# Moving the chunk products of an SSD scan from a shared PSUM bank to the bank of the transposes

## The diff under test

The products of all four chunks go to bank 5, as `cb0` to `cb3` in its fixed order; the semaphores `e_cb` and `e_cbm` and the waits on them go. The third chunk's product and its mask move one step later. ScalarE's copies of keys and of three of the four inputs out of bank 5 move one step later, and are issued in `scan_hi`, behind what ScalarE does there for the current group in the same or the earlier step. GpSimd's `first_buffers` (three memsets and two DMA issues for the attention that follows) moves from the second chunk of the last group to that group's start.

```diff
--- before.py
+++ after.py
@@ -98,7 +98,8 @@
 
 def fifth_bank_uses():
 
-    at = {"B": -16, "x0": -4, "x1": -2, "x2": 0, "x3": 2, "meta": 3, "cb0": 6, "back0": 19, "back1": 22, "back2": 29, "back3": 36}
+    at = {"B": -16, "x0": -4, "x1": -2, "x2": 0, "x3": 2, "meta": 3, "cb0": 6, "cb1": 13, "back0": 19, "cb2": 21, "back1": 22,
+          "cb3": 27, "back2": 29, "back3": 36}
     return {key: n for n, (_, key) in enumerate(sorted((STEP * g + t, (name, g)) for g in range(SG) for name, t in at.items()))}
 
 DIFF = [(w, f) for f in range(4) for w in ("dk", "dq", "dv")] + [("do", f) for f in range(4)]
@@ -391,7 +392,6 @@
         d_dtT, d_dtc = sem("d_dtT"), sem("d_dtc")
         h_full, h_hi, g_full, g_hi = sem("h_full"), sem("h_hi"), sem("g_full"), sem("g_hi")
         o_post, s_round, m_gs = sem("o_post"), sem("s_round"), sem("m_gs")
-        e_cb, e_cbm = sem("e_cb"), sem("e_cbm")
         d_wd, x_out, x_back, c5_done, c5_free, c_xm, e_off = (sem(x) for x in ("d_wd", "x_out", "x_back", "c5_done", "c5_free", "c_xm", "e_off"))
         e_hi, m_full, m_hi, b_yhi = (sem(x) for x in ("e_hi", "m_full", "m_hi", "b_yhi"))
         f_ylo = sem("f_ylo")
@@ -1286,7 +1286,6 @@
                 pe.wait_ge(p_xds, 4 * g + 1)
                 if g:
                     pe.wait_ge(e_h, 4 * g)
-                    pe.wait_ge(e_cbm, 3 * g)
                 nc.tensor.matmul(bank[4], Brow[g % 2][0:META, 3, :], xds[0:META, :], start=True, stop=True).then_inc(e_st, 1)
 
             def segments(n):
@@ -1304,13 +1303,8 @@
 
                 c = CTt[g % 2][:, i * P:(i + 1) * P]
                 pe.wait_ge(c_out, 6 * g + 2)
-                keys = BT[g % 2][:, META + i * P:META + (i + 1) * P]
-                if i == 0:
-                    fifth_free("cb0", g)
-                    nc.tensor.matmul(bank[5][:, 0:P], keys, c, start=True, stop=True).then_inc(c5_done, 1)
-                    return
-                pe.wait_ge(e_h, 4 * g + i + 1)
-                nc.tensor.matmul(bank[4][:, 0:P], keys, c, start=True, stop=True).then_inc(e_cb, 1)
+                fifth_free(f"cb{i}", g)
+                nc.tensor.matmul(bank[5][:, 0:P], BT[g % 2][:, META + i * P:META + (i + 1) * P], c, start=True, stop=True).then_inc(c5_done, 1)
 
             def old_state(g, i):
 
@@ -1324,8 +1318,6 @@
 
                 pe.wait_ge(p_xds, 4 * g + i + 2)
                 pe.wait_ge(e_h, 4 * g + i + 1)
-                if i:
-                    pe.wait_ge(e_cbm, 3 * g + i)
                 nc.tensor.matmul(bank[4], Brow[g % 2][:, i, :], xds[:, :], start=True, stop=True).then_inc(e_st, 1)
 
             def outputs(g, i):
@@ -1361,7 +1353,7 @@
                 for i in range(NT):
                     if o == 4 + 7 * i:
                         segments(4 * g + i)
-                    if o == 6 + 7 * i:
+                    if o == (6, 13, 21, 27)[i]:
                         products(g, i)
                     if o == 8 + 7 * i:
                         old_state(g, i)
@@ -1976,7 +1968,7 @@
                     nc.scalar.activation(xm[:, k6 - 2, :], cacc[:, i % 2, 0:META], ACT.Copy).then_inc(c_xm, 1)
                 elif k6 == 0:
                     if g >= 2:
-                        act.wait_ge(e_cb, 3 * (g - 1))
+                        act.wait_ge(c5_done, fifth("cb3", g - 2) + 1)
                     nc.scalar.activation(BT[g % 2][:], cacc[:, 0, :], ACT.Silu, bias=bias).then_inc(c_out, 1)
                 else:
                     if g >= 2:
@@ -2050,8 +2042,10 @@
 
             def scan_hi(g, o):
 
-                if o == 3:
-                    input_rows(g, 3)
+                if o == -15:
+                    key_rows(g)
+                if o in (-3, -1, 1, 3):
+                    input_rows(g, (o + 3) // 2)
                 for i in range(NT):
                     if o == 12 + 7 * i:
                         row_norm(4 * g + i)
@@ -2166,11 +2160,6 @@
                 for q, o in groups_at(g, t):
                     if o in (5, 12, 19, 26):
                         decay_exp(4 * q + (o - 5) // 7)
-                for q, o in groups_at(g, t):
-                    if o == -16:
-                        key_rows(q)
-                    if o in (-4, -2, 0):
-                        input_rows(q, (o + 4) // 2)
                 for q, o in groups_at(g, t):
                     scan_hi(q, o)
                 if (g, t) == (3, 11):
@@ -2744,16 +2733,10 @@
 
             def decayed(g, i):
 
-                n = 4 * g + i
-                if i == 0:
-                    k = fifth("cb0", g)
-                    dve.wait_ge(c5_done, k + 1)
-                    nc.vector.tensor_tensor(CBm[:], bank[5][:, 0:P], upper, ALU.mult).then_inc(c5_free, 1)
-                    dve.wait_ge(c5_free, k + 1)
-                else:
-                    dve.wait_ge(e_cb, 3 * g + i)
-                    nc.vector.tensor_tensor(CBm[:], bank[4][:, 0:P], upper, ALU.mult).then_inc(e_cbm, 1)
-                    dve.wait_ge(e_cbm, 3 * g + i)
+                n, k = 4 * g + i, fifth(f"cb{i}", g)
+                dve.wait_ge(c5_done, k + 1)
+                nc.vector.tensor_tensor(CBm[:], bank[5][:, 0:P], upper, ALU.mult).then_inc(c5_free, 1)
+                dve.wait_ge(c5_free, k + 1)
                 dve.wait_ge(e_exp, n + 1)
                 nc.vector.tensor_tensor(Mt[:], Mt[:], CBm[:].unsqueeze(1).broadcast_to([P, 8, P]), ALU.mult).then_inc(e_m, 1)
 
@@ -2801,7 +2784,7 @@
                 if o == 7:
                     first_state(g)
                 for i in range(NT):
-                    if o == 7 + 7 * i:
+                    if o == (7, 14, 22, 28)[i]:
                         decayed(g, i)
                     if o == 10 + 7 * i and i < 3:
                         next_state(g, i)
@@ -3115,6 +3098,9 @@
                 if g:
                     gated(4 * g - 1)
                 pool.wait_ge(c5_free, fifth("meta", g) + 1)
+                if g == 3:
+                    pool.wait_ge(e_gated, 12)
+                    first_buffers()
                 if g:
                     pool.wait_ge(e_st, 4 * g)
                     pool.wait_ge(e_y, 4 * g)
@@ -3150,8 +3136,6 @@
                             .then_inc(p_h, 1)
                         decays(i + 1)
                         gated(n)
-                    if n == 13:
-                        first_buffers()
             gated(15)
 
             pool.wait_ge(nB_done, n_after(("ps", 3, 1))[1])
```

## The program it belongs to

```python
seg = a_cs[..., :, None] - a_cs[..., None, :]
decay = jnp.exp(jnp.where(causal, seg, -jnp.inf))
cb = jnp.einsum("bclgn,bcsgn->bcgls", cm, bm)
y_diag = jnp.einsum("bcgls,bcgrls,bcsgrp->bclgrp", cb, decay, xdt)
decay_states = jnp.exp(a_cs[..., -1:] - a_cs)
states = jnp.einsum("bclgn,bcgrl,bclgrp->bcgrpn", bm, decay_states, xdt)
...
y_off = jnp.einsum("bclgn,bcgrpn,bcgrl->bclgrp", cm, h_in, jnp.exp(a_cs))
return (y_diag + y_off).reshape(Bsz, Lp, H, P)
```

## Where the time went without the edit

| | |
|---|---|
| time, median of 3 runs | 2563.28 us (2563.24 to 2575.16) |
| the profiled execution: time, span | 2575.16 us, 2573.1 us |
| mean granted TensorE clock | 0.972 |
| TensorE busy, share of the span | 2427.1 us, 94% |
| VectorE, ScalarE, GpSimd busy | 1287.7, 872.4, 386.4 us (50%, 34%, 15%) |
| TensorE busy from 1700 to 2000 us, in the scan | 98.21, 98.24 and 98.84 us of each 100 |

### One profiled run, no edit

How to read it: one execution, slowest core, us unless ns; L and a number is a source line. 1 busy time by engine, 2 the same in 40 slices (tenths; PEclk the granted TensorE clock), 3 DMA queues, 4 the chain that set the end, 5 groups by cost and what they waited for, 6 DMA issues and landing times.

```text
span 2573.1 us, 34466 instructions
## 1 busy us (share of the span) xinstructions
PE 2427.1 (94%) x14270; PEld 2027.5 (79%) x14270; DVE 1287.7 (50%) x2067; ACT 872.4 (34%) x1455; POOL 386.4 (15%) x311
## 2 busy tenths in 40 slices
PE   7799999999988999998999998999999999999997
PEld 3588888888877777665888886988988878877777
DVE  1485544453545777774333335365665444444332
ACT  2142111111214444543222224454545344345321
POOL 0240000000012544501000001143334300000000
PEclk9899999999999999998999998999999999999998
DMA  9833332331431111112333332221222121111222
GB/s 320 244 88 99 99 115 79 103 115 51 126 119 50 50 34 34 50 33 66 98 93 93 94 98 82 66 64 58 63 80 66 50 74 59 50 50 50 90 90 91
DMA packets 252063, 220.71 MB, mean 86 GB/s; under 512 B 7352, under 2 KB 243283, under 8 KB 251524
## 3 DMA queue, kind: packets, MB, share of 16 engines
q1 hardware_dynamic: 248392, 217.86, 27.4%
q10 hardware_dynamic: 3260, 0.58, 0.2%
q0 software_dynamic: 256, 0.07, 0.0%
HBM read 214.23 MB, written 6.26 MB: 86 GB/s over the span
## 4 chain that ended last, share of the span: by engine, by line
PE 57%; DVE 5%; ACT 3%; issue 2%; POOL 1%; DVEq 0%; ACTq 0%; POOLq 0%
PE two L649 10%; PE bank L1250 5%; PE bank L1438 4%; PE bank L649 3%; PE bank L1246 3%; PE bank L1230 3%; PE two L1192 3%; PE bank L1419 2%; PE bank L979 2%; PE bank L1113 2%; PE two L1458 2%; PE two L1087 2%; PE two L1207 1%; PE bank L949 1%; PE bank L961 1%
## 5 line engine op out<-in xcount | busy, mean ns | idle before, releaser
L2384 DVE TENSOR_TENSOR wL<-ring,wH 128x512 fp32r<-128x512 f32 x224 | 183.5, 833 | 231.8 <-ACT wH L1699 231.7
L2373 DVE TENSOR_TENSOR wL<-ring,wH 128x2048 fp32r<-128x2048 f32 (+1 forms) x80 | 180.6, 2258 | 232.2 <-ACT wH L1690 232.0
L1690 ACT ACTIVATE wH<-ring 128x2048 fp32r<-128x2048 f32 (+1 forms) x80 | 149.4, 1868 | 358.3 <-DMA ring<-in_ffn_w_out 76.7
L649 PE MATMUL two<-h1H,wH 128*128 128x512 f32 x496 | 198.1, 399 | 0.0
L649 PE MATMUL two<-h1L,wH 128*128 128x512 f32 x496 | 196.0, 395 | 0.0
L649 PE MATMUL two<-h1H,wL 128*128 128x512 f32 x496 | 195.7, 394 | 0.0
L1699 ACT ACTIVATE wH<-ring 128x512 fp32r<-128x512 f32 x224 | 133.8, 623 | 60.8 <-PE bank L1230 21.1
L2289 DVE SCALAR_TENSOR_TENSOR adacc<-ring,cond,adacc 128x256 f32<-128x256 f32 x308 | 123.8, 477 | 0.0
L2994 POOL TENSOR_TENSOR rstd<-rstd,sq 128x768 f32<-128x768 f32 (+1 forms) x15 | 30.4, 2026 | 619.4 <-ACT sq L1726 618.1
L1250 PE MATMUL bank<-unH,wH 128*128 128x272 f32 (+1 forms) x384 | 117.3, 305 | 0.0
L1761 ACT ACTIVATE gateS<-two 128x512 f32<-128x512 f32 x44 | 26.3, 598 | 261.4 <-PE bank L654 106.4
(11 more groups left out here) (602 smaller groups left out, 6932.5 us busy)
## 6 DMA issues: line engine op xcount, KB each, us to landing
ring<-in_ffn_w_in SPq DMA_DIRECT2D x88, 512.0 KB
ring<-in_w_in SPq DMA_DIRECT2D x40, 1024.0 KB
ring<-in_w_ada SPq DMA_DIRECT2D x32, 1024.0 KB
early<-in_w_ada SPq DMA_DIRECT2D x16, 1024.0 KB, 11.6
ring<-in_ffn_w_out SPq DMA_DIRECT2D x16, 1024.0 KB
ring<-in_diff_w_in SPq DMA_DIRECT2D x12, 1024.0 KB
ring<-in_w_proj_ssd SPq DMA_DIRECT2D x8, 1024.0 KB
ring<-in_ffn_w_out SPq DMA_DIRECT2D x8, 768.0 KB
```

The costliest lines, as they stand in the source:

```text
L649: m = nc.tensor.matmul(bank[3 * s + half], w, r[:, 0:LAT], start=i == 0, stop=i == n - 1)
L1690: nc.scalar.activation(hi, raw, ACT.Copy).then_inc(w_hi, 1)
L2373: nc.vector.tensor_tensor(lo, raw, hi.bitcast(F32), ALU.subtract).then_inc(w_lo, 1)
L2384: nc.vector.tensor_tensor(lo, raw, hi.bitcast(F32), ALU.subtract).then_inc(q_lo, 1)
```

## Expected

TensorE's in-order queue was taken to bound the scan. Delays from bank 5's new links and GpSimd's buffers summed to +22 us, taken as 18 for overlap, giving 2581 us, range 2568 to 2593.

## Measured

Change in run time: +1.3%.

| | before | after |
|---|---|---|
| time, median of 4 executions each | 2564.56 us (2563.24 to 2575.16) | 2600.83 us (2595.32 to 2603.43) |
| ratio, with its 95% interval | | 1.0126 (1.0102 to 1.015) |
| profiled execution: time, span | 2575.16 us, 2573.1 us | 2597.35 us, 2595.3 us |
| mean granted TensorE clock in it | 0.972 | 0.969 |

The change makes the kernel slower (the two medians alone give a ratio of 1.014, inside the interval). To see where, take one stretch of the scan in both traces: from the first matmul of the first chunk's segments to the first attention scores. Both kernels do the same matmuls there. These are the answers for the two stretches, first of the kernel before, then of the changed one: stretch, its length, busy time and instructions of PE, PEld, DVE, ACT and POOL, the granted clock, the share and rate of DMA.

A forecast was written before the change was run, and what follows sets the result against it.

The forecast's parts named there:

- TensorE's queue sets the pace: In the scan, TensorE's in-order queue is filled with projection bursts, other engines hide behind it; waits at its head matter.
- The second chunk's product: Bank 5, behind the later key copy: outputs 3.6 us later in the first group, 2 us each in groups two and three.
- The fourth product: Bank 5, behind an input copy moved behind a split: about 2.5 us at each of three boundaries, +7.5 us.
- the transposes of finished rows behind the third product's mask: Third chunk's mask moves behind a convolution, so these transposes come about 1.6 us later: +4.8 us in three groups.
- the last group's meta state: GpSimd's 5.5 us buffer block ahead of it meets roughly 3.3 us of slack: +2.2 us.
- The sum, cut from 22 to 18 us: All terms in the scan add to +22 us; 18 us was taken because some delays overlap.
- 15 of its 22 us on ScalarE's later copies: Second chunk's product +3.6 us in group one, +4 us in groups two and three; fourth chunk's product +7.5 us.
- The other way out: ScalarE runs early enough to hide bank 5's links; losing the 2.44 us wait leaves 2561 us; chances: faster 0.06, same 0.24.

## Afterwards

### Why the direction was right and the size wrong

The forecast was a slowdown of 18 us, to 2581 us. The changed kernel took 2600.83 us, 36 us more than the 2564.56 us before it.

The main cause of the measured slowdown is the three new links in bank 5's fixed order, the chunk products of the second, third and fourth chunk of each group. With the products of all chunks moved to that bank, and no other part of the change, the kernel took 2597.66 us where the kernel before took 2567.35 us beside it. The scan (from the first chunk's segments to the first attention scores, 434.6 us before) grew by 22.8 us, with the whole change by 24.0 us.

- **That TensorE's queue sets the pace, so that waits at its head become idle time: right.** The rise of TensorE's idle time in the scan, 18.4 us, is to the tenth the new waits less those that vanished (26.1 - 7.7). The page "PSUM — Partial Sum Buffer" of the Trainium skill, section "Engine vs sequencer instructions", has matmuls start and complete in program order. The trace agrees: while the second product of the first group waited 6.54 us for the keys' copy, none of the matmuls queued behind it ran.
- **The single waits: near.** The second chunk's product, behind the copy of the turned keys, was put at 3.6 us net in the first group; 6.5 us of wait came, where 3.0 (2.4 for the mask, 0.6 for the decay multiply) had gone: 3.5 net. In the second and third group it waited 1.6 us, not 2. The fourth product, behind an input's copy, waited 2.9 us, not 2.5, at three group boundaries; the transposes of finished rows behind the third product's mask 1.5 to 1.9 us, where 1.6 was said; the last group's meta state 2.0 us for GpSimd's buffers, where 2.2 was said. Two small waits (0.8 us at the third input's transposes, 0.2 us at the third product) had no term. The sum, cut from 22 to 18 us because delays would overlap, met the 18.4 us of idle time: TensorE's waits for weights (3.5 us) and for copies of projection results (1.2 us) went as the new ones came. The cut had named neither, so that its size fits is partly luck.
- **That the time would rise by these 18 us: wrong, and this is the step that failed.** The sum held no term for TensorE's clock: it took the waits alone for the whole rise. The scan's same 2906 matmuls were busy 5.6 us longer, 426.91 us against 421.33, with the granted clock at 0.97 of full where it had been 0.99. The first group shows it. In the changed kernel its wait of 6.54 us ends at 1682.97; the kernel before waits 2.44 us there, until 1682.21. These are the 20 us around and behind the end of these waits, first in the kernel before and then in the changed one, with the clock third from the end:

```profile
1680.00:1700.00 20.00, 17.20 (x110) 16.40 (x111) 12.28 (x16) 13.87 (x27) 14.83 (x10) 0.83 0.16 53
```
```profile
1680.00:1700.00 20.00, 16.82 (x93) 14.60 (x93) 7.83 (x12) 11.24 (x22) 10.82 (x9) 0.69 0.16 53
```

  Some of the 20 us was spent at the lower of the two levels, 1.2 instead of 2.4 GHz, in both kernels, and more in the changed one: 93 matmuls, not 110, in nearly the same busy time. The page "TensorE: Matmul & The Clock Gate", section "What's actually happening", of the Trainium skill says that an idle array falls to 1.2 GHz. The trace agrees in that the clock is 0.69 around the longer wait and 0.83 around the shorter one. How much a wait costs this way is not settled: with the fourth product alone back in bank 4 the scan had 14.6 us more idle time than before, and only 0.8 us more busy time.
- **The rest of the distance.** The first medians differ by 36 us, the two traces by 22 in span, all of it in the scan. The unchanged kernel itself took 2562.23 to 2577.74 us in 19 later executions, with a mean granted clock of 0.977 in the fastest and 0.969 in the slowest. That is 1.9 us for each 0.001 of clock between these two, and 1.6 us by a straight line through all 19. The eight executions of the changed kernel have a median of 2598.34 us and a mean clock of 0.969, the 19 of the kernel before 2569.21 us and 0.974. An estimate from these: 0.005 of clock is about 8 to 10 us, the scan's 5.6 us among them, and with 18.4 us of idle time that makes 26 to 28 of the 29 us between the medians. What lies outside the scan was not tried by a run, and its cause stays open. The base of the forecast, 2563.28 us, lay at the low end of that spread, 5.9 us under the later median.
- **The causes behind the waits: partly wrong.** The forecast put 15 of its 22 us on ScalarE's later copies. That the copies would make the second and fourth product wait was so: their waits came to 18.3 us. But with the late copies alone and the products left in bank 4 the kernel took 2569.68 us beside 2569.21 us before, no difference that can be measured. With the copies put back early in the changed kernel it still took 2595.94 us. Those waits shrank from 18.3 to 2.6 us, but the transposes of the third input then waited 8.2 us for the fourth product's mask, and TensorE's idle time fell by 2.5 us only. So the late copies decide at which link TensorE stands; that it stands at all comes from the links.
- **The other way out, that ScalarE, without the copies ahead of its row norms, would run early enough to hide the links: refuted.** In the first group ScalarE did come to its row norm earlier, 0.92 us behind the start of the decay's exponential (1677.31 to 1678.23) instead of 1.45, and TensorE still waited 6.54 us there.
- **GpSimd's buffers: small.** Moved alone they brought a 2.0 us wait and 2572.74 us; the interval of the ratio to before (0.9996 to 1.0033) includes 1, so the time shows no change.

Left open is how the cost splits among the three links. The split of the waits moves with the rest of the code: with the products moved alone the links of the second, third and fourth product held 2.6, 9.2 and 8.2 us, in the whole change 9.6, 5.0 and 9.5 us. With the fourth product alone back in bank 4 the scan was 8.6 us shorter than the changed kernel's, but over half of that was busy time, at a higher granted clock (0.98 against 0.97), and some waits passed on to other places.

### What to carry to other kernels

When a PSUM bank is used in a fixed order, a new use costs not its 0.4 us of matmul alone but a whole hand-over: write, read by another engine, release; count for each new use whether the reader comes to it before TensorE comes to the use behind it. Moving the copies that release the bank only shifts the wait to the next link, as the 2595.94 us with early copies show, so price the order and not one wait. And do not stop at the sum of waits: here 18.4 us of idle time came with 5.6 us more busy time for the same matmuls in the scan, as the clock was lower behind several of the waits.

### What was not expected of the hardware

The clock was lower behind some of the short, scattered waits too, not only behind the long one. Around a single wait of 2.92 us in the changed kernel the granted clock was 0.91 from 1720 to 1740 us, where the kernel before had 1.00 in the same stretch:

```profile
1720.00:1740.00 20.00, 17.08 (x126) 16.43 (x126) 13.41 (x17) 12.77 (x23) 4.72 (x3) 0.91 0.20 53
```

The low part lies behind the wait: 1.00 from 1720 to 1726 us, 0.67 from 1730 to 1735 and 1.00 again after that. A wait of 1.97 us did it too: with GpSimd's buffers moved alone the clock was 0.66 from 1965 to 1970 us, where that wait ends at 1965.28.

It did not happen each time. The changed kernel has the same wait, 2.91 us, at the next group's boundary, ending at 1844.27, and there the clock stayed at 1.00 from 1839 to 1859 us. So the cost does not follow the idle time: the buffers alone added 1.4 us of idle time and 2.8 us of busy time, while the kernel with the fourth product in bank 4 had 14.6 us more idle time than the kernel before and only 0.8 us more busy time. What decides it no run here shows.
